# Tap chunks copied out of PSUM before the short convolution, and a new order of ScalarE's work in a slot

**Trace summary.** The page is one execution under the profiler, slowest core; times in us unless marked ns, Lnnn a source line. Parts: engine busy times, 40 slices in busy tenths (PEclk is TensorE's granted clock), DMA queues, the critical chain, the costliest instruction groups (busy, mean ns, idle before and its releaser), DMA issues. The chain is left out here.

```text
span 1386.1 us, 32632 instructions; the slowest of 8 cores (1378.6 to 1386.1 us)
## 1 busy us (share of the span) xinstructions
PE 1082.6 (78%) x11260; PEld 643.7 (46%) x11260; DVE 877.5 (63%) x1616; ACT 570.5 (41%) x1228; POOL 606.3 (44%) x662
## 2 busy tenths in 40 slices
PE   1677877886887798868787888878966788689994
PEld 0445554553554465444454555545654444344442
DVE  0245478878868948787867667575452255557777
ACT  0344543443444445434444354443432365333333
POOL 2132167767756824646432414234141001336654
PEclk9778997997897999989999999999997989799998
DMA  9961231130131133211122222322256937977763
GB/s 144 160 98 17 54 49 17 25 64 17 23 52 30 33 53 55 44 23 38 32 43 42 38 38 47 54 45 38 47 93 115 172 66 141 189 218 244 243 217 118
DMA packets 54000, 112.15 MB, mean 81 GB/s; under 512 B 21056, under 2 KB 33728, under 8 KB 51008
## 3 DMA queue, kind: packets, MB, share of 16 engines
q0 software_dynamic: 21648, 66.79, 29.7%
q1 hardware_dynamic: 32192, 43.28, 10.5%
HBM read 156.38 MB, written 21.07 MB: 128 GB/s over the span
## 5 line engine op out<-in xcount | busy, mean ns | idle before, releaser
L651 PE MATMUL ps<-t 128*128 128x345 bf16 (+3 forms) x2496 | 499.7, 344 | 88.7 <-DVE t L1094 49.6
L651 PEld LDWEIGHTS ps<-t 128*128 128x128 bf16 x2496 | 233.7, 103 | 236.3 <-issue 101.7
L1094 DVE SCALAR_TENSOR_TENSOR t<-ps,t 128x342 f32<-128x342 f32 (+1 forms) x360 | 204.8, 569 | 80.3 <-ACT t L861 63.4
L1129 DVE SCALAR_TENSOR_TENSOR t<-t 128x1024 f32<-128x1024 f32 x120 | 164.0, 1367 | 4.7
L210 POOL DMA_DIRECT2D t<-w_blk x76 | 46.0, 606 | 247.7 <-PE ps L651 162.9
L869 ACT CAST t<-t 128x128 bf16<-128x128 f32 x128 | 38.3, 299 | 233.6 <-DVE t L1012 233.3
L1566 PE MATMUL ps<-t 128*128 128x512 bf16 x576 | 131.4, 382 | 3.7 <-DVE t L1751 3.6
L1253 POOL TENSOR_TENSOR t<-t 128x342 bf16<-128x342 bf16 (+1 forms) x72 | 57.7, 801 | 143.8 <-ACT t L885 127.6
L1273 POOL TENSOR_SCALAR t<-t 128x128 f32<-128x128 f32 x120 | 108.3, 902 | 12.8 <-POOL t L1275 11.1
L866 ACT ACTIVATE t<-ps,t 128x128 bf16<-128x128 f32 x128 | 47.2, 369 | 158.0 <-PE ps L615 158.0
L1012 DVE SCALAR_TENSOR_TENSOR t<-t,ps 128x128 f32<-128x128 f32 x128 | 44.0, 344 | 89.6 <-PE ps L618 88.9
(11 more groups left out here) (255 smaller groups left out, 2024.7 us busy)
## 6 DMA issues: line engine op xcount, KB each, us to landing
t<-w_blk POOLq DMA_DIRECT2D x76, 512.0 KB, 6.0
t<-xres SPq DMA_DIRECT2D x18, 512.0 KB, 5.5
t<-sdelta SPq DMA_DIRECT2D x16, 512.0 KB, 7.7
odelta_s<-t SPq DMA_DIRECT2D x16, 512.0 KB, 5.0
y<-t SPq DMA_DIRECT2D x8, 1024.0 KB, 4.6
t<-w_out POOLq DMA_DIRECT2D x3, 2048.0 KB, 27.1
t<-xo POOLq DMA_DIRECT2D x2, 2364.0 KB, 68.1
t<-ck POOLq DMA_DIRECT2D x4, 1024.0 KB, 10.6
```

What stands on the lines that cost most here:

```text
L651: ins = e.matmul(out=psb[ci % 2][:, 0:n_], lhsT=wt(w)[:, k, :], rhs=m[:, k, c0:c0 + n_], start=k == 0, stop=k == 15)
L1094: ins = e.scalar_tensor_tensor(out=av[:, 0:w], in0=bk[:, q:q + w], scalar=pv[:, PV_QW + 4 * fc + q:PV_QW + 4 * fc + q + 1], in1=av[:, 0:w] ...
L1129: o.inc(e.scalar_tensor_tensor(out=hv, in0=src, scalar=cw, in1=hv, op0=ALU.mult, op1=ALU.add))
```

**Starting point.**

| | before |
|---|---|
| time, median of 3 runs | 1391.54 us |
| the profiled execution's own time | 1387.62 us |
| its span (slowest of 8 cores) | 1386.1 us |
| TensorE matmuls busy | 1082.6 us (78%) |
| VectorE busy | 877.5 us (63%) |
| ScalarE busy | 570.5 us (41%) |
| GpSimd busy | 606.3 us (44%) |
| mean granted TensorE clock, this core | 0.913 |

**Task.**

```python
proj = jnp.einsum("bld,de->ble", x, w_in)
glu_a, glu_b, conv_gate, qkv, dn_gate, beta_in, decay_in, mem_q, mem_gate = jnp.split(proj, splits, axis=-1)
...
qkv_c, qkv_state = causal_dwconv(qkv, qkv_prev, qkv_conv_w)     # y[t] = sum_q w[q] * x[t - 3 + q]
qkv_c = jax.nn.silu(qkv_c)
q, k, v = jnp.split(qkv_c, 3, axis=-1)
q = l2_normalize(q.reshape(b, l, DN_HEADS, DN_HEAD_DIM)) * (DN_HEAD_DIM ** -0.5)
k = l2_normalize(k.reshape(b, l, DN_HEADS, DN_HEAD_DIM))
...
o, s_final = gated_delta_rule(q, k, v, g, beta, s0)             # chunk-wise: tinv = (eye + m)^-1, then a walk over the chunks
```

**Patch.** ScalarE copies the whole chunk, with its three columns of history, from PSUM into one SBUF buffer `raw`; that copy gives the bank back to TensorE. A second ScalarE pass makes the first tap from `raw`, and VectorE's three taps read `raw`. The copy waits for the third tap of the chunk before. The samples' four taps go to a tile of their own, `accS`, six slots after the end of their chunk instead of ahead of its first tap, and their SiLU one slot later still. In a slot ScalarE's queue had the order chunk, walk, SiLU, inverse; it now has inverse, chunk, walk, SiLU, samples' SiLU.

```diff
-        accs = sb(dl2, [128, 940])
-        acc = [accs[:, 470 * i:470 * i + 470] for i in range(2)]
+        raw = sb(dl2, [128, 345])
+        accs = sb(dl2, [128, 684])
+        acc = [accs[:, 342 * i:342 * i + 342] for i in range(2)]
+        s_ac = sem("s_pac")
...
+        accS = sb(dl2, [128, 16, 8])
+        s_cvS, s_silS = sem("s_pcvS"), sem("s_psilS")
...
         # TensorE, ahead of a chunk
                                 if ci >= 2:
-                                    f = FROM[ci - 2]
                                     e.wait_ge(s_tap, ci - 1)
-                                    if f in CONVN:
-                                        e.wait_ge(s_cv, CONVN[f])
...
         # ScalarE: this block moves behind the inverse's evictions
                         for c in P_END.get(prev(b, j, 1), []):
...
-                            if CONVN[c] > 2:
-                                e.wait_ge(s_sil, sil(CONV_AT[CONVN[c] - 2]))
                             if c in OWNS:
                                 m = OWNS[c]
                                 if m > 1:
-                                    e.wait_ge(s_cv, CONVN[OWN_AT[m - 1]])
+                                    e.wait_ge(s_cvS, m - 1)
...
-                            e.activation(out=acc[CONVN[c] % 2][:, 0:w], in_=bk[:, 3:3 + w], func=AF.Copy, scale=pv[:, PV_QW + 4 * fc + 3:PV_QW + 4 * fc + 4]).then_inc(s_tap, 1)
+                            if CONVN[c] > 1:
+                                e.wait_ge(s_cv, CONVN[c] - 1)
+                            e.copy(out=raw[:, 0:3 + w], in_=bk[:, 0:3 + w]).then_inc(s_tap, 1)
+                            if CONVN[c] > 2:
+                                e.wait_ge(s_sil, sil(CONV_AT[CONVN[c] - 2]))
+                            e.wait_ge(s_tap, CI[c] + 1)
+                            e.activation(out=acc[CONVN[c] % 2][:, 0:w], in_=raw[:, 3:3 + w], func=AF.Copy, scale=pv[:, PV_QW + 4 * fc + 3:PV_QW + 4 * fc + 4]).then_inc(s_ac, 1)
...
         # ScalarE: the walk's evictions and the SiLU follow as before, then
-                            if c in OWNS:
-                                e.activation(out=(kTs, vTs, qTs)[x][:, h, :], in_=acc[CONVN[c] % 2][:, 342:470], func=AF.Silu).then_inc(s_sil, 1)
+                        for c in P_END.get(prev(b, j, 7), []):
+                            if c in OWNS:
+                                e.wait_ge(s_cvS, OWNS[c])
+                                e.activation(out=(kTs, vTs, qTs)[c[1]][:, c[0] % 8, :], in_=accS[:].rearrange("p s l -> p (s l)"), func=AF.Silu).then_inc(s_silS, 1)
...
         # VectorE: taps 0 and 1 one slot after the chunk's end, tap 2 two slots after, as before
-                            e.wait_ge(s_tap, CI[c] + 1)
-                            if c in OWNS and qs[0] == 0:
-                                sv = av[:, 342:470].rearrange("p (s l) -> p s l", l=8)
...
+                            e.wait_ge(s_ac, CONVN[c])
                             for q in qs:
                                 o.wait()
-                                ins = e.scalar_tensor_tensor(out=av[:, 0:w], in0=bk[:, q:q + w], scalar=pv[:, PV_QW + 4 * fc + q:PV_QW + 4 * fc + q + 1], in1=av[:, 0:w], op0=ALU.mult, op1=ALU.add)
+                                ins = e.scalar_tensor_tensor(out=av[:, 0:w], in0=raw[:, q:q + w], scalar=pv[:, PV_QW + 4 * fc + q:PV_QW + 4 * fc + q + 1], in1=av[:, 0:w], op0=ALU.mult, op1=ALU.add)
...
+                        for c in P_END.get(prev(b, j, 6), []):
+                            if c not in OWNS:
+                                continue
+                            m, fc = OWNS[c], 8 * kind_of(c) + c[0] % 8
+                            cw = [pv[:, PV_QW + 4 * fc + q:PV_QW + 4 * fc + q + 1] for q in range(4)]
+                            e.wait_ge(s_pre, m)
+                            if m > 1:
+                                e.wait_ge(s_silS, m - 1)
+                            o.inc(e.tensor_scalar(out=accS[:], in0=pres[:, :, 3:11], scalar1=cw[3], scalar2=None, op0=ALU.mult))
+                            for q in range(3):
+                                o.wait()
+                                ins = e.scalar_tensor_tensor(out=accS[:], in0=pres[:, :, q:q + 8], scalar=cw[q], in1=accS[:], op0=ALU.mult, op1=ALU.add)
+                                if q == 2:
+                                    ins.then_inc(s_cvS, 1)
+                                else:
+                                    o.inc(ins)
```

More of the change, by code:

```diff
@@ L411, in build_nc @@
                         OWN_AT[OWNS[c]] = c
-        FROM = {ci: c for c, ci in CI.items()}
         def sil(c):
-            return CONVN[c] + sum(1 for d in OWNS if CONVN[d] <= CONVN[c])
+            return CONVN[c]
         SQR = {}
@@ L712, in _ @@
                             if n == 16:
-                                e.wait_ge(s_sil, sil((15, 2, 2)))
+                                e.wait_ge(s_silS, 24)
                             else:
@@ L826, in _ @@
                     for j in range(24):
[L828 to L845, removed]
-                            if CONVN[c] > 2:
-                                e.wait_ge(s_sil, sil(CONV_AT[CONVN[c] - 2]))
-                            if c in OWNS:
-                                m = OWNS[c]
-                                if m > 1:
-                                    e.wait_ge(s_cv, CONVN[OWN_AT[m - 1]])
[L853 to L860, removed]
-                            e.activation(out=acc[CONVN[c] % 2][:, 0:w], in_=bk[:, 3:3 + w], func=AF.Copy, scale=pv[:, PV_QW + 4 * fc + 3:PV_QW + 4 * fc + 4]).then_inc(s_tap, 1)
@@ L888, in _ @@
-                        if slot(b, j) - 1 in D_AT:
-                            decays(*D_AT[slot(b, j) - 1])
                         n, what = a_step(*prev(b, j, 1))
@@ L921, in _ @@
                             e.copy(out=XD[n % 2][0:64, :, :].rearrange("p t n -> p (t n)"), in_=psb[7][0:64, :]).then_inc(s_aS, 1)
+                        for c in P_END.get(prev(b, j, 1), []):
+                            n, x, jj = c
+                            ci, h = CI[c], n % 8
+                            bk = psb[ci % 2]
+                            e.wait_ge(s_pj, PJ[c])
+                            if n == 17:
+                                if x < 2:
+                                    e.wait_ge(s_sil, sil((15, 2, 2)))
+                                else:
+                                    e.wait_ge(s_kvo[x % 2], 16 * (x // 2))
+                                    e.wait_ge(s_kvd, x - 1)
+                                e.copy(out=kvst[x % 2], in_=bk[:, 0:256]).then_inc(s_tap, 1)
+                                continue
+                            if x == 3 or n == 16:
+                                e.activation(out=mixT[:, x if n == 16 else 4 + h, 384 * jj:384 * jj + 384], in_=bk[:, 0:384], func=AF.Silu).then_inc(s_tap, 1)
+                                continue
+                            fc = 8 * kind_of(c) + h
+                            w = CH3[jj][1]
+                            if c in OWNS:
+                                m = OWNS[c]
+                                if m > 1:
+                                    e.wait_ge(s_cvS, m - 1)
+                                if h >= 2:
+                                    e.wait_ge(s_qd[h % 2], 16 * (h // 2))
+                                e.wait_ge(s_hist[h % 2], 16 * (h // 2 + 1))
+                                o.inc(e.copy(out=pres[:, :, 0:3], in_=hist[h % 2][:, kind_of(c), :].rearrange("p (s r) -> p s r", r=3)))
+                                sv = bk[:, 343:471].rearrange("p (s l) -> p s l", l=8)
+                                o.inc(e.copy(out=pres[:, :, 3:11], in_=sv))
+                                e.copy(out=ost[h % 2][:, kind_of(c), 0:48].rearrange("p (s r) -> p s r", r=3), in_=sv[:, :, 5:8])
+                                e.copy(out=ost[h % 2][:, kind_of(c), 48:51], in_=bk[:, 340:343]).then_inc(s_pre, 1)
+                            if CONVN[c] > 1:
[5 more added lines that the diff above has]
+                            e.activation(out=acc[CONVN[c] % 2][:, 0:w], in_=raw[:, 3:3 + w], func=AF.Copy, scale=pv[:, PV_QW + 4 * fc + 3:PV_QW + 4 * fc + 4]).then_inc(s_ac, 1)
@@ new lines, in _ @@
+                        n, t, h = b, j // 3, b % 8
+                        if 0 <= n <= 15 and j % 3 == 1:
+                            e.wait_ge(s_um, bt_no(n, t))
+                            e.activation(out=ubf[:], in_=psb[2][:, 128:256], func=AF.Copy, scale=cc[n % 2][:, t:t + 1]).then_inc(s_ub, 1)
+                        if 0 <= n <= 15 and j % 3 == 2:
+                            e.wait_ge(s_sf, bt_no(n, t))
+                            e.copy(out=Sb[:, h, :], in_=Sf[:, h, :]).then_inc(s_sb, 1)
@@ new lines, in _ @@
+                        for c in P_END.get(prev(b, j, 3), []):
+                            n, x, jj = c
+                            if x == 3 or n >= 16:
+                                continue
+                            h, w = n % 8, CH3[jj][1]
```

(23 more changed lines are left out.)

**Outcome.** Run time went up by 6.0%.

The changed kernel takes 1475.82 us (median of 4 runs) against 1392.0 us for the kernel before on the same chip: ratio 1.0603, 95% interval 1.0581 to 1.0625. It is 83.8 us slower.

A forecast was written before the change was run, and what follows sets the result against it. TensorE was taken to set the pace in the fused loop's second half, stopped by waits for the PSUM bank and the inverse's copies. 22.6 + 13 - 11 - 7 = 17.6 us gained, so 1374 us, range 1348 to 1397 us.

The forecast's parts named there:

- 20 ns more for each tap: VectorE's 360 taps reading SBUF instead of PSUM: some 20 ns more each, a cost of 7 us.
- The order of ScalarE's slot: Inverse's copies no longer behind a chunk's eviction, the walk's and a SiLU: half of 26.1 us of TensorE waits, 13 us gained.
- The bank's early release: PSUM bank returned after one ScalarE copy instead of three taps: half of 45.2 us of TensorE waits, 22.6 us gained.
- The second ScalarE pass: About 0.55 us more per chunk, ahead of the walk's eviction at one chunk in three: half of 22 us, 11 us lost.
- The way to the slow side that the prediction named: Copy waits for previous chunk's third tap, delaying the walk: 0.3 us at 72 chunks, bank waits worth nothing, near 1405 us.

**Why the prediction was wrong.**

The forecast was 1374 us, faster by about 18 us; the changed kernel took 1475.8 us, 83.8 us slower than the 1392.0 us of the kernel before.

**The main cause: the taps read SBUF, where GpSimd gets in their way.** With the source of the three taps alone moved from PSUM to an SBUF tile, in the kernel before and with every wait kept, the time went from 1389.8 to 1433.3 us: 43.5 us, half of the loss. With the taps put back on PSUM in the changed kernel, and the bank held until the third of them again, 40.8 of the 83.8 us went away; with ScalarE's order put back too, the same edit gave 46.9 us. VectorE's 360 taps took 569 ns each out of PSUM (555 to 577) and 690 ns out of SBUF (553 to 2274); beside GpSimd's multiplies of 1.9 and 2.2 us two taps took 3.63 us, where two PSUM taps beside one took 1.24. SBUF as a source costs nothing by itself: on the 8 cores 1,307 SBUF taps had no GpSimd instruction beside them, and they took 555 to 578 ns, 571 in the mean. Only 73 to 79 of a core's 360 taps took over 650 ns. With the taps alone moved, VectorE's 360 taps took 681 ns each, 112 ns x 360 = 40.3 us more, about the 43.5 us that the kernel lost. The Trainium skill, page "SBUF — State Buffer", section "Who interferes with whom", says that a VectorE instruction with two SBUF inputs contends with a GpSimd instruction that reads SBUF, because its second input comes over an interface that the two share, and that with at most one SBUF input, outside its two-port modes, it doesn't; both halves agree with the durations here (690 ns in the mean with two SBUF inputs, 577 ns at most with one).

The step that failed: the prediction allowed 20 ns more for each tap, 7 us in all, from a 128-column SBUF tap of the samples. It read a mean, and a mean alone. The row of that tap in the trace before has a median of 352 ns and a maximum of 933, and that of the conv group's wide taps, which read SBUF twice as well, a median of 1285 and a maximum of 2462:

```profile
L1091 DVE SCALAR_TENSOR_TENSOR t<-t x72: 350/352/933, 457.5 to 940.2; 128x128 f32<-128x128 f32 x72
```

```profile
L1129 DVE SCALAR_TENSOR_TENSOR t<-t x120: 1269/1285/2462, 190.2 to 683.0; 128x1024 f32<-128x1024 f32 x120
```

The sum had no term for GpSimd, which was busy for 606.3 us before the change, and the price was six times the allowance: 121 ns a tap in the changed kernel.

**The order of ScalarE's slot was booked as a gain of 13 us and was a loss.** The prediction saw TensorE waiting for the inverse's copies and took it that moving them ahead would cost nothing else. With the order alone in the kernel before, that wait went, and the time rose by 28.7 us, to 1418.5. An inverse step is the last thing that TensorE does in a slot, so a ScalarE that takes its copy first stands idle (64.8 us ahead of the transposed copy alone in the changed kernel, where there was no such wait before) while a finished chunk and the walk's product lie ready. VectorE's taps start late, and the output norm and walk behind them. Put back in the changed kernel, the order gave 14.2 us, and 20.3 us where the taps were on PSUM again.

**The bank's early release was worth nothing that shows.** The prediction counted half of 45 us of TensorE's waits, 22.6 us. The waits did go: 49.6 us became 1.5 us. But with PSUM taps and the bank held until the third tap the changed kernel was 40.8 us faster, nearly the 43.5 us that the SBUF taps cost by themselves without any release; the difference of 2.7 us, no more than the runs scatter, is all that is left for the release, and with ScalarE's order put back the same comparison leaves none (46.9 us). No run gives the bank back early with the taps on PSUM, so what the release is worth without slow taps behind it stays open. What TensorE no longer waited for at the bank, it waited for elsewhere: 83.7 us for the output norm (30.3 before), 58.5 us for the walk's cast (35.6 before).

**The second ScalarE pass was put at 11 us; the longer way took 22.7 us.** That is what stayed with both order and taps put back (1415.6 against 1392.9 us), and it holds the moved sample taps too. The three parts, each alone, add up to 28.7 + 43.5 + 22.7 = 94.9 us against 83.8 measured. Of the 11.1 us between, 8.4 are overlap of the order and the longer way, which together, with the taps on PSUM, cost 43.0 us and not 51.4; the rest is within the scatter. How the 22.7 us divide among the second pass, the wait for the single buffer and the sample taps stays open; a second buffer took no more than 4 us off the changed kernel (1472.1 against 1475.8, intervals overlapping), but with SBUF taps and the new order in place.

**The way to the slow side that the prediction named was not the one taken.** It was the copy's wait for the third tap of the chunk before. ScalarE did wait 50.0 us there, and two buffers, which allow a copy one chunk earlier, changed the time by less than the intervals resolve. Its 1405 us for that way, 0.3 us at each of 72 chunks with the bank's release worth nothing, leaves out the 11 us that the prediction had put on the second pass: by its own terms it comes to 1407 us without them and 1418 us with them.

**Half of the lost time shows as slower matmuls.** The profiled span grew by 88.2 us. TensorE's idle time took 43.5 us of that (equal to the price of the taps by chance), and the same 11,260 matmuls were busy for 44.7 us longer, at a mean granted clock of 0.876 instead of 0.913. The prediction, which weighed waits alone, had no term for it.

**What to carry to other kernels.**

Before an operand of a VectorE instruction moves from PSUM to SBUF, count its SBUF inputs and look at what GpSimd runs beside it. The median duration (571 and 574 ns here) shows nothing, the maximum does, and instructions of that kind that the kernel already has show it before anything is built (352 ns in the median, 933 at most). A wait that disappears from the list is a gain only if the engine's next release was not just behind it; 79 us of waits vanished here (49.6 + 37.2 - 1.5 - 6.5) and the kernel lost 84. In a queue that runs in order, put last what is released last, even if it is the most wanted.

**What the runs showed of the hardware.**

**A tap out of SBUF waits until GpSimd's instruction ends.** The figures of this part are worked out from the single instructions of the trace after, on all 8 cores. A tap that began while one GpSimd tensor_tensor of 128 or more columns was running, with over 0.21 us of it to go, ended 0.366 to 0.376 us after that instruction, in all 236 cases: multiplies, adds and squares, bf16 and fp32. So a tap loses what the other has left. On the profiled core a tap took 2.16 us in the mean beside the 128x1024 bf16 mask multiply, 0.99 beside the 64x512 bf16 add, 0.83 beside the 128x342 bf16 squares and 0.61 beside the 128x128 fp32 add, by the GpSimd instruction that overlapped it most. Beside GpSimd's 128x128 tensor_scalar, which reads one tensor, 56 taps took at most 0.693 us though that instruction had 0.21 to 0.98 us to go. The PSUM taps stayed at 0.577 us or less beside every one of them.

GpSimd is held as well where the tap came first. Its 128x128 add, begun inside a tap that met nothing else, took 792 ns in the mean (45 cases) and 455 ns beside PSUM taps (101 cases). The mean of all 120 adds, 713 ns after and 649 before, is not the taps' doing alone: with the taps on PSUM again it was 727 ns.

The loss also shows as clock. The mean granted clock of 0.876 instead of 0.913 is a mean between the levels 1.2 and 2.4 GHz; from 300 to 400 us, where TensorE was busy for 76.7 us instead of 78.7, it read 0.81 instead of 0.86. It came back with the time: 0.914 in the median of each die before the change, 0.899 with SBUF taps alone (1433.3 us), 0.877 and 0.878 in the changed kernel, and 0.911 and 0.906 with both put back (1415.6 us). No run changes the clock by itself, so how much of it follows from the longer waits is not shown.
